# Moving the h buffers and l_lo by 64 bytes in SBUF

### What is the reference?

```python
def reference(x, mem, ...):
    x = first_block(x, mem, ...)     # MLA layer, then sliding-window layer, each with memory
                                     # cross attention and a squared-relu MLP of width 4096
    return second_block(x, c, ...)   # even_layer, then odd_layer

def even_layer(x, c, ...):
    h = modulate(rms_norm(x, mix_norm), sh_m, sc_m)
    u = h @ w_in
    a_b, a_c, a_x, r_gate, r_x = jnp.split(u, cuts, axis=-1)
    y_a = a_b * causal_depthwise_conv(a_c * a_x, conv_a_w)
    xr = causal_depthwise_conv(r_x, conv_b_w) + conv_b_b
    y_b = jax.nn.gelu(r_gate) * rg_lru(xr, ...)
    x = x + g_m * (jnp.concatenate([y_a, y_b], axis=-1) @ w_out)
    hf = modulate(rms_norm(x, ffn_norm), sh_f, sc_f)
    return x + g_f * ((jax.nn.silu(hf @ w_gate) * (hf @ w_up)) @ w_down)

def squared_relu_mlp(h, w_up, w_down):
    a = jax.nn.relu(h @ w_up)
    return (a * a) @ w_down
# odd_layer: the same frame around stick-breaking attention, and the same gated FFN
```

### What was edited?

`line_h` grows from 48 to 64 floats a partition, and the unused `line_b` of 16 floats is dropped, so every tensor between them (`h_wide`, `h_both`, `x_squares`, `h_full`, `mem_k1`, `mem_v1`, `ident`, `ones`, `col_a`, `col_b`, `mod`, `modg`, `scratch`, `negmax`, `sums`, the position tensors, `final_gain`, `shift_out`, `lru_shift`, `silu_c`, `lam4`, `gqk`) lies 64 bytes higher, and those in front and behind, the arena among them, stay. In the arena, `l_lo` moves from element 2048 to 2064, also 64 bytes.

```diff
@@ -185,7 +185,7 @@
         m_hi = nc.alloc_sbuf_tensor_at("m_hi", [P, KD, T], F32R, offset=nc.sbuf_base - 4 * KD * T)
         xT = sb("xT", [P, KD, T])
 
-        line_h = sb("line_h", [P, 48])
+        line_h = sb("line_h", [P, 64])
         quadrant_sum, negsink = line_h[:, 0:32], line_h[:, 32:32 + SWA_HEADS]
         h_wide = sb("h_wide", [P, 2, KD, T + 2], F32R)
         h_at = nc.sbuf_base - 8 * KD * (T + 2)
@@ -214,7 +214,6 @@
         silu_c = sb("silu_c", [P, KD])
         lam4 = sb("lam4", [P, 6, 4])
         gqk = sb("gqk", [P, 1])
-        sb("line_b", [P, 16])
         ada_part = sb("ada_part", [P, ADA_GROUPS, 16])
@@ -299,7 +298,7 @@
         gate_c = at("gate_c", 2064, [P, 4, T])
         gelu_r = at("gelu_r", 3088, [P, 4, T])
         l_hi = at("l_hi", 0, [P, KD, T], F32R)
-        l_lo = at("l_lo", 2048, [P, KD, T], F32R)
+        l_lo = at("l_lo", 2064, [P, KD, T], F32R)
         rx = at("rx", 4112, [P, 4, T + 4])
```

### Where does the old version spend its time?

The page is one execution under the profiler, slowest core; times in us unless marked ns, Lnnn a source line. Parts: engine busy times, 40 slices in busy tenths (PEclk is TensorE's granted clock), DMA queues, the critical chain, the costliest instruction groups (busy, mean ns, idle before and its releaser), DMA issues.

```text
span 1179.5 us, 22907 instructions
## 1 busy us (share of the span) xinstructions
PE 1164.6 (99%) x9549; PEld 1128.3 (96%) x9549; DVE 882.3 (75%) x1177; ACT 633.9 (54%) x853; POOL 98.2 (8%) x147
## 2 busy tenths in 40 slices
PE   8999999999999999999999999999999999999998
PEld 8999999999998999999999999999988779999998
DVE  5876788878767788878889888887678658766543
ACT  7558576634357576535468563433456556543332
POOL 0000001111043001111100001110000000000000
PEclk9999999999999999999999999999999999999999
DMA  8452578896662578788554568868745515576352
GB/s 318 148 179 72 179 251 272 297 320 236 212 233 73 181 266 281 262 297 318 193 211 139 162 195 276 299 237 286 243 167 211 178 44 168 176 257 226 115 186 79
DMA packets 150059, 248.96 MB, mean 211 GB/s; under 512 B 5553, under 2 KB 80922, under 8 KB 149978
## 3 DMA queue, kind: packets, MB, share of 16 engines
q1 hardware_dynamic: 135858, 197.17, 49.7%
q0 software_dynamic: 13952, 50.60, 11.6%
q10 hardware_dynamic: 168, 0.04, 0.0%
HBM read 246.74 MB, written 1.05 MB: 210 GB/s over the span
## 4 chain that ended last, share of the span: by engine, by line
PE 92%; DVE 1%; issue 1%; POOL 0%; ACT 0%; DVEq 0%
PE ps L2158 28%; PE ps L2159 27%; PE ps L2160 27%; PE ps L2442 2%; PE ps L2308 1%; PE ps L2755 1%; PE ps L2424 1%; PE ps L2729 1%; PE ps L2411 1%; PE ps L2771 1%; DVE w_lo L1263 1%; PE ps L2243 0%; PE ps L2410 0%; PE ps L2756 0%; PE ps L2733 0%
## 5 line engine op out<-in xcount | busy, mean ns | idle before, releaser
L1263 DVE TENSOR_TENSOR w_lo<-raw,w_hi 128x2048 fp32r<-128x2048 f32 (+4 forms) x196 | 412.9, 2145 | 92.9 <-ACT w_hi L748 92.6
L748 ACT ACTIVATE w_hi<-raw 128x2048 fp32r<-128x2048 f32 (+4 forms) x196 | 342.1, 1790 | 162.9 <-PE ps L2160 162.8
L2158 PE MATMUL ps<-h_both,w_hi 128*128 128x256 f32 (+1 forms) x1296 | 362.0, 279 | 3.4 <-issue 1.6
L2160 PE MATMUL ps<-h_both,w_lo 128*128 128x256 f32 (+1 forms) x1296 | 360.7, 278 | 0.0
L2159 PE MATMUL ps<-h_both,w_hi 128*128 128x256 f32 (+1 forms) x1296 | 360.7, 278 | 0.0
L2158 PEld LDWEIGHTS ps<-h_both,w_hi 128*128 128x128 f32 (+1 forms) x1296 | 245.1, 189 | 4.4 <-issue 4.0
L2159 PEld LDWEIGHTS ps<-h_both,w_hi 128*128 128x128 f32 (+1 forms) x1296 | 242.7, 187 | 0.1
L2160 PEld LDWEIGHTS ps<-h_both,w_lo 128*128 128x128 f32 (+1 forms) x1296 | 242.7, 187 | 0.0
L2158 PE MATMUL ps<-a_both,w_hi 128*128 128x256 f32 x864 | 239.9, 278 | 0.0
L2159 PE MATMUL ps<-a_both,w_hi 128*128 128x256 f32 x864 | 239.5, 277 | 0.0
L2160 PE MATMUL ps<-a_both,w_lo 128*128 128x256 f32 x864 | 239.5, 277 | 0.0
(11 more groups left out here) (423 smaller groups left out, 1812.8 us busy)
## 6 DMA issues: line engine op xcount, KB each, us to landing
ada_raw<-in_l_ada_w POOLq DMA_DIRECT2D x96, 512.0 KB, 7.0
raw<-in_mlp_w_up SPq DMA_DIRECT2D x32, 1024.0 KB, 6.5
raw<-in_mlp_w_down SPq DMA_DIRECT2D x32, 1024.0 KB, 6.5
raw<-in_l_ffn_w_gate SPq DMA_DIRECT2D x22, 1024.0 KB, 5.5
raw<-in_l_ffn_w_up SPq DMA_DIRECT2D x22, 1024.0 KB, 9.3
raw<-in_l_ffn_w_down SPq DMA_DIRECT2D x16, 768.0 KB, 5.7
raw<-in_l_w_qkv SPq DMA_DIRECT2D x12, 1024.0 KB, 6.4
raw<-in_l_w_in SPq DMA_DIRECT2D x10, 1024.0 KB, 6.3
```

Of the source, the lines that this page charges most:

```text
L748: nc.scalar.activation(w_hi[:, s.slot, cut], raw[:, s.slot, cut], ACT.Copy).then_inc(split_hi, 1)
L1263: nc.vector.tensor_tensor(w_lo[:, s.slot, cut], raw[:, s.slot, cut], w_hi[:, s.slot, cut].bitcast(F32), ALU.subtract).then_inc(split_lo, 1)
L2158: nc.tensor.matmul(to, sh, mh, start=first, stop=False, skip_group_check=True)
L2160: return nc.tensor.matmul(to, sl, mh, start=False, stop=last, skip_group_check=True)
```

### How long did it take before?

| | |
|---|---|
| time, median of 3 runs (lowest, highest) | 1181.12 us (1175.44, 1182.17) |
| the profiled execution's own time | 1181.12 us |
| its span | 1179.5 us |
| TensorE matmul busy | 1164.6 us, 99% |
| TensorE weight load busy | 1128.3 us, 96% |
| VectorE busy | 882.3 us, 75% |
| ScalarE busy | 633.9 us, 54% |
| TensorE share of the chain that ended last | 92% |
| granted TensorE clock | 1.0 |

### Faster or slower?

Slower: a run takes 1.4% more time than it did.

The kernel became slower. After the change it took 1195.29 us (median of 4 runs, 1194.58 to 1195.95), the kernel before took 1178.28 us in the same session (median of 4, 1174.02 to 1182.17): a ratio of 1.0145, 95% interval 1.0116 to 1.0174. Later sessions timed the kernel before more often, with medians of 1182.42 us (25 runs, 1174.82 to 1190.05) and 1182.92 us (12 runs, 1174.62 to 1188.43); against those the change costs about 1.1%, though the kernel after was not timed again in these sessions.

What follows compares the result with a forecast made beforehand. The prediction took TensorE to bound the kernel, busy for 1164.6 of 1179.5 us. Its terms summed to 0 us, give or take 4 us, so it forecast 1180 us, range 1171 to 1187 us.

Steps and rivals of the forecast that it cites:

- TensorE bounds the kernel: Whole kernel: TensorE is busy for 1164.6 of 1179.5 us, its matmuls carrying 92% of the chain that ended last.
- The only thing that can change: Moved tensors: no instruction, wait, size or order changes, only how long an instruction takes at another address.
- The operands show nothing to gain by shape: Matmul durations: 256 columns take 278 ns from h_both, 276 from l_lo; 258 columns 284 from h_wide and u_lo.
- One address gives two rates: h_both matmuls: 114.0 ns in one stretch, 117.7 ns in another at the same address, speaking against placement as cause.
- The sum is 0, 4 us at most: Whole change: 0 us, give or take a nanosecond on 3,864 matmuls that read h_both, 4 us either way.
- The mirror image: h_both and h_wide matmuls: new placement conflict, as large as the 12 us possible gain, giving 1193 us; slower by over 1% 0.06.
- l_lo: forecast as no change: Matmuls from l_lo, 276 ns: nothing to gain; VectorE's writes into it are four instructions beside TensorE's work.

### Why was the prediction wrong?

The main cause: after the change h_both and the weights w_hi and w_lo start at the same place modulo 256 bytes, where h_both had been 64 bytes off. TensorE loads the next weights while it streams the moving operand (weight loads are busy 96% of the span, matmuls 99%). With both starting alike, the step, that is the time from the start of one matmul to the start of the next, is 120.0 ns instead of 113.3 or 117.8 ns. In the two traces the mean step of the h_both matmuls of 256 columns went from 115.4 to 119.9 ns; over 3,912 of them that is +17.5 us, where the span grew by 13.5 us. The rest is given back, mostly by a_both (-2.6 us), which in this execution ran in the 113.3 ns rhythm throughout. Moving the h buffers alone, 64 bytes down to a place 128 bytes from the weights modulo 256, gave 1191.45 us, 0.8% over before, and 118.7 ns for h_both. The whole change with the weights moved by 64 bytes too left h_both at its new address, gave it 113.4 ns back in the MLPs (117.9 ns in the first gated FFN), and put a_both, which had not moved, at 118.7 ns instead.

- "TensorE bounds the kernel, 99% busy, so a term on it is a term of the time." Right: all of the difference lies in steps of TensorE, and no wait grew.
- "The only thing that can change is how long an instruction takes at another address." Right of the change, but it took the unchanged kernel for steady. That kernel itself takes another time from execution to execution: traced twice, its span was 1179.5 and 1187.6 us, and 25 timings of it lay between 1174.82 and 1190.05 us.
- "The operands show nothing to gain by shape: h 278 ns, l_lo 276 ns, h_wide and u_lo both 284 ns." The rows were right but could not show it. Every 256-column operand compared there started 64 bytes off the weights modulo 128, and in the 258-column ones the chunks start at changing places (in h_wide they are 1,032 bytes apart). The kernel before held no large stage with moving operand and weights aligned, so its rows had no price for it, and likeness among samples of one placement was read as proof that placement doesn't matter.
- "One address gives two rates, 114.0 and 117.7 ns, which speaks against placement as the cause." This is the step that failed. The two rates are real, and not due to the address: the same program, traced twice, has its second MLP once at 113.3 and once at 117.8 ns. But a second cause does not exclude the first. With h and the weights starting alike there is a third step, 120.0 ns, and the MLPs and both gated FFNs have it.
- "The sum is 0, 4 us at most." Mis-sized by that step. The allowance was 1 ns on 3,864 matmuls; the trace has 3,912 with 256 columns, and their mean step grew by 119.9 - 115.4 = 4.5 ns, 17.5 us.
- "The mirror image, a new conflict of the same size, would give 1193 us." This was the measured case, given a chance of 6% (slower by over 1%). That its 12 us come near is luck: they were the difference of the two rhythms, 113.3 and 117.7 ns, and of two latencies, 278 and 284 ns, and none of these is the cost of the new placement. The prediction asked only whether an address is good in itself, not what it is relative to the weights.
- l_lo: forecast as no change; the 192 matmuls of its stage went from 113.4 to 117.8 ns in mean, 0.8 us, and those that read l_lo itself to 119.9 ns. This is the placement and not the 117.8 ns rhythm: in both traces that had l_lo at its new place, with the weights where they were, nearly all single steps of the stage lie between 115 and 122 ns, many at either end, while that rhythm has steps of 117 to 119 ns. In all four traces with l_lo unmoved the stage is at 113.4 ns.

The Trainium skill, "TensorE: Matmul & The Clock Gate", in the step on LDWEIGHTS of Part 2 ("Step-by-step: what each phase is for"), says that "Loading the next tile's weights doesn't steal SBUF read bandwidth from the running matmul." That these loads overlap the matmuls agrees with the trace, whose weight loads are busy 96% of the span beside matmuls at 99%. That the two reads leave each other alone does not agree: in a kernel of matmuls alone, with no other engine active, the same weights gave 113.3 or 120.0 ns by the address of the moving operand, and the same moving operand 117.8 or 120.0 ns by the address of the weights. The measurement decides. Which of the two reads gives way no run shows: between the two traces of the full kernel the mean duration of a weight load with h_both rose too, from 188 to 192 ns.

What is shown and what is not. Shown: the step depends on both addresses together, and other engines are not needed for it. Shown as well: the start being the same is not the only dear case; with the matmuls alone, 96 bytes apart modulo 256 took 120.0 ns too, so the rule by which the distance sets the step is open beyond the distances tried. Only argued: that the collision is one between the reads of weights and of moving data inside SBUF; no row shows the inside. Open: what picks the 113.3 or the 117.8 ns rhythm. It changes from execution to execution, and it often carries over from one stage to the next, but how often each comes also differs between programs: with all of the change but the h buffers, h_both kept its placement and yet 10 runs lay at 1187.2 us or above, 0.7% over before, and with the h buffers moved by 384 bytes, 64 above the weights modulo 256 where they had been 64 below, 10 runs lay at 1188.1 us or above. In the kernel of matmuls alone, with the moving operand 64 above the weights modulo 256, it was 117.8 ns throughout at one pair of start addresses and 113.3 ns at another. So the small moves of other tensors are not free, though their cost cannot simply be added to that of h: after the change, and with the h buffers alone moved, a_both kept the 113.3 ns rhythm in the MLPs and the gated FFNs of the trace, and in the two kernels just named much of it was at 117.8 ns. The h buffers alone, 64 bytes up as in the change, were not run.

### What carries over to other kernels?

Where a TensorE-bound kernel streams short fp32r matmuls with a new weight chunk for each, look at the start addresses of moving operand and weights as a pair: 64 bytes apart modulo 128 cost 113.3 or 117.8 ns here, equal modulo 128 cost 118.7 to 120.0 ns, and in the kernel of matmuls alone 96 bytes apart cost 120.0 ns. So the size of a small tensor in front of the operands may be worth 1% of the kernel. Rates at one placement said nothing of another, and two rates at one address do not rule the address out. A kernel whose times spread over 15 us needs more than three or four runs before a ratio near 1% is believed.

### What did the runs show of the hardware that had not been expected?

- The step from matmul to matmul (128x128 fp32r weights, 256 moving columns, clock 1.0) took few values: 113.3 and 117.8 ns with the two addresses 64 bytes apart modulo 128, 118.7 ns with 128 apart modulo 256, 120.0 ns with 0 apart modulo 256. In one section each of a kernel of matmuls alone, 160 apart modulo 256 gave 117.3 ns and 96 apart 120.0 ns.
- The 117.8 ns rhythm arises without any other engine at work, and the same program takes it in other stages in another execution: spans of 1179.5 and 1187.6 us. The difference of 8.1 us fits about 1,980 more matmuls at the slower step, 8.8 us, so the rhythm can account for the spread of before, 1174.6 to 1190.1 us; only two of its executions were traced. The two kernels with the h buffers 0 or 128 bytes from the weights modulo 256, and a_both 64 off, spread over 1.4 us each.
- With 258 columns moving the buffer made next to no difference: the 480 matmuls of h_wide changed by -0.3 us in sum, a step of 120.9 ns before and 120.3 ns after. Its chunks lie 1,032 bytes apart and so start at changing places both times; this does not show that placement is free with 258 columns.
